# Moving a 50 MB zero fill, the weight splits and the scatter quotas of a one-core encoder layer

**Profiler page.** One profiled execution on the slowest core, in us unless ns is written; L12 is line 12 of the kernel. 1 busy time (PEld: TensorE's weight loads), 2 busy tenths in 40 slices (PEclk: granted clock), 3 DMA queues, 4 the chain that ended last, 5 costly groups with the idle time before them and its releaser, 6 DMA issues. The chain is left out here.

```text
span 3781.4 us, 47421 instructions
## 1 busy us (share of the span) xinstructions
PE 3369.7 (89%) x16719; PEld 2864.2 (76%) x16719; DVE 2618.3 (69%) x4637; ACT 1100.3 (29%) x2170; POOL 1839.8 (49%) x1390
## 2 busy tenths in 40 slices
PE   5997789799989989999997999969988886979898
PEld 4996654344679989999997998958777775767666
DVE  4911744444339889999995777758777767979895
ACT  2321223344322211111112222224333333433343
POOL 4877033400000001788885778858878873333320
PEclk8998868888899999999998999989999998999999
DMA  5798269800311135555555999989999988999995
GB/s 189 289 364 309 88 282 420 324 23 1 106 53 44 38 114 176 170 169 172 176 174 188 352 349 357 366 311 347 322 325 321 318 297 332 394 387 395 393 383 180
DMA packets 281862, 945.34 MB, mean 250 GB/s; under 512 B 54432, under 2 KB 155936, under 8 KB 218688
## 3 DMA queue, kind: packets, MB, share of 16 engines
q1 hardware_dynamic: 193728, 498.58, 37.7%
q0 software_dynamic: 86208, 437.73, 30.8%
q10 hardware_dynamic: 1728, 6.49, 0.4%
HBM read 742.76 MB, written 199.45 MB: 249 GB/s over the span
## 5 line engine op out<-in xcount | busy, mean ns | idle before, releaser
L1586 POOL DMA_INDIRECT scratch_gates<-routes_merged,routes_at x768 | 1024.2, 1334 | 626.4 <-DVE routes_merged L1818 364.2
L2044 PE MATMUL val_acc<-n_hi 128*128 128x512 f32 x1536 | 623.6, 406 | 165.1 <-DVE n_lo L2079 160.9
L2046 PE MATMUL val_acc<-n_hi,n_lo 128*128 128x512 f32 x1536 | 612.8, 399 | 0.0
L2045 PE MATMUL val_acc<-n_lo,n_hi 128*128 128x512 f32 x1536 | 612.7, 399 | 0.0
L1633 POOL DMA_INDIRECT sparse_rows<-in_uv_rows,routes_at x256 | 370.0, 1445 | 403.2 <-DVE mixed L1667 344.6
L1644 DVE CUSTOM_DVE_ANT_0 sparse_rows<-sparse_rows,mixed 128x1024 f32<-128x1024 f32 x288 | 350.3, 1221 | 230.3 <-DMA sparse_rows<-in_uv_rows,routes_at 208.8
L2044 PEld LDWEIGHTS val_acc<-n_hi 128*128 128x128 f32 x1536 | 297.7, 194 | 264.6 <-DVE n_lo L2068 179.6
L123 PE MATMUL route_hidden<-n_hi,route_u_both 128*128 128x384 f32 x1280 | 432.5, 338 | 11.6 <-DMA route_u_both<-scratch_u_split 11.6
L124 PE MATMUL route_hidden<-n_lo,route_u_both 128*128 128x384 f32 x1280 | 434.3, 339 | 0.0
L125 PE MATMUL route_hidden<-n_hi,route_u_both 128*128 128x384 f32 x1280 | 432.8, 338 | 0.0
L1667 DVE SCALAR_TENSOR_TENSOR mixed<-sparse_rows,sparse_coef,mixed 128x1024 f32<-128x1024 f32 x288 | 364.1, 1281 | 21.9 <-ACT sparse_coef L1658 21.9
(11 more groups left out here) (292 smaller groups left out, 6284.5 us busy)
## 6 DMA issues: line engine op xcount, KB each, us to landing
val_v_raw<-in_v_rows SPq DMA_DIRECT2D x256, 512.0 KB, 6.3
route_u_both<-scratch_u_split SPq DMA_DIRECT2D x80, 1024.0 KB, 5.6
scratch_u_split<-inproj_u_both POOLq DMA_DIRECT2D x54, 1024.0 KB, 5.3
scratch_gates<-gate POOLq DMA_DIRECT2D x32, 1536.0 KB, 79.6
val_gate<-scratch_gates SPq DMA_DIRECT2D x256, 192.0 KB, 6.3
val_coef<-scratch_hidden SPq DMA_DIRECT2D x256, 192.0 KB, 7.0
scratch_hidden<-route_hidden_out SPq DMA_DIRECT2D x160, 192.0 KB
mixed<-in_peer_u POOLq DMA_DIRECT2D x54, 512.0 KB, 6.3
```

The lines of the kernel that those rows point to most:

```text
L1586: pool.indirect_dma_start(self.t["gates"].rearrange("c r (l o) -> (c r l) o", o=1), bass.IndirectOffsetOnAxis(ap=self.routes.at[:, i, slot ...
L2044: nc.tensor.matmul(out, c_hi[:, s, tok], v_hi[:, s, to], start=(j == 0), stop=False)
L2045: nc.tensor.matmul(out, c_hi[:, s, tok], v_lo[:, s, to], start=False, stop=False)
L2046: last = nc.tensor.matmul(out, c_lo[:, s, tok], v_hi[:, s, to], start=False, stop=(j == KEYS - 1))
```

**Old kernel.**

| | before |
|---|---|
| median of three runs | 3776.85 us (3775.64 to 3788.5) |
| profiled execution | 3783.17 us |
| span of its profile | 3781.4 us |
| TensorE busy | 3369.7 us (89%) |
| VectorE busy | 2618.3 us (69%) |
| GpSimd busy | 1839.8 us (49%) |
| bytes read and written | 945.34 MB, mean 250 GB/s |

**Reference program.**

```python
def peer_rows(xr, wq, k1, k2, u_tab, v_tab):
    ...
    best, flat = lax.top_k(cand, PEER_TOPK)
    ...
    expert = row * N_KEYS + col
    gate = jax.nn.softmax(best, axis=-1)
    u_sel = jnp.take(u_tab, expert, axis=0)
    act = jax.nn.gelu(jnp.einsum('lhkd,ld->lhk', u_sel, xr).astype(f32), approximate=False)
    coef = (gate * act).astype(xr.dtype)
    return jnp.einsum('lhk,lhkd->ld', coef, jnp.take(v_tab, expert, axis=0))
```

**Modification.** The zero fill moves from GpSimd's program in attention (32 transfers of 128 rows of 3072 values) to its program in retrieval (96 transfers of 128 rows of 1024 values); the wait for it moves to the head of GpSimd's program in routing. The input projection splits 40 tiles in place of 54, attention 40 in place of 26, and in attention GpSimd issues the loads and stores of them, which SyncE did. Merging takes one instruction for each of the 128 slots of a tile, in place of 24 instructions over 2048 values. The quotas of indirect writes go from 320 to 350 by the end of routing, and from 460 to 500 by the end of hidden.

```diff
-ZERO_COLS = 3072
+ZERO_COLS = 1024
...
-CHUNK_SLOTS = 16
-CHUNKS_OF = HK // CHUNK_SLOTS
+SAME_ROWS = 8
...
-SCATTER_FROM, ROUTE_SCATTERS = 17, 320
-HIDDEN_SCATTERS = 460
+SCATTER_FROM, ROUTE_SCATTERS = 17, 350
+HIDDEN_SCATTERS = 500
...
-FIRST_SPLITS = 54
+FIRST_SPLITS = 40
@@ attention_phase, SyncE
-                presplit.load(sp, 0)
-                for j in range(presplit.tiles):
-                    if j + 1 < presplit.tiles:
-                        presplit.load(sp, j + 1)
-                    presplit.store(sp, j)
                 for p in range(2, PAIRS):
                     sp.wait_ge(pv_done, 4 + JN * (p - 1))
                     inputs.load(sp, p, p % 2)
@@ attention_phase, GpSimd
-                nc.gpsimd.memset(zeros, 0.0).then_inc(zeros_cleared, 1)
-                pool.wait_ge(zeros_cleared, 1)
-                gates = t["gates"].rearrange("c r l -> (c r l)").rearrange("(a p f) -> a p f", p=P, f=ZERO_COLS)
-                for a in range(ZERO_DMAS):
-                    pool.dma_start(gates[a], zeros).then_inc(zeroed, 16)
+                presplit.load(pool, 0)
                 for j in range(presplit.tiles):
+                    if j + 1 < presplit.tiles:
+                        presplit.load(pool, j + 1)
                     presplit.split(pool, j)
+                    presplit.store(pool, j)
@@ retrieval_phase, GpSimd
+                nc.gpsimd.memset(zeros, 0.0).then_inc(zeros_cleared, 1)
+                pool.wait_ge(zeros_cleared, 1)
+                gates = t["gates"].rearrange("c r l -> (c r l)").rearrange("(a p f) -> a p f", p=P, f=ZERO_COLS)
+                for a in range(ZERO_DMAS):
+                    pool.dma_start(gates[a], zeros).then_inc(zeroed, 16)
@@ Scatter.issue
-                pool.wait_ge(self.routes.merged_ready, CHUNKS_OF * (i + 1))
+                pool.wait_ge(self.routes.merged_ready, HK * (i + 1))
@@ routing_phase
-        same = sb("same", [P, 2, CHUNK_SLOTS, HK])
+        same = mixed[:, 1, :SAME_ROWS * HK].rearrange("p (s k) -> p s k", s=SAME_ROWS)
...
             def _(pool):
+                pool.wait_ge(zeroed, 16 * ZERO_DMAS)
                 for j in range(EARLY_ROUTE):
                     scatter.issue(pool, route_scatters[j])
...
-                    wide = [P, CHUNK_SLOTS, HK]
-                    for c in range(0, CHUNKS_OF, 2):
-                        pair = [(u, slice((c + u) * CHUNK_SLOTS, (c + u + 1) * CHUNK_SLOTS)) for u in range(2)]
-                        if i or c:
-                            dve.wait_ge(routes.merged_ready, CHUNKS_OF * i + c)
-                        for u, slots in pair:
-                            last = nc.vector.tensor_tensor(same[:, u], expert[:, i].unsqueeze(1).to_broadcast(wide),
-                                                           expert[:, i, slots].unsqueeze(2).to_broadcast(wide), ALU.is_equal)
-                        link(last)
-                        for u, slots in pair:
-                            last = nc.vector.tensor_tensor(same[:, u], same[:, u], routes.gate[:, i].unsqueeze(1).to_broadcast(wide), ALU.mult)
-                        link(last)
-                        for u, slots in pair:
-                            nc.vector.tensor_reduce(routes.merged[:, i, slots], same[:, u], AX.X, ALU.add).then_inc(routes.merged_ready, 1)
+                    for slot in range(HK):
+                        row = same[:, slot % SAME_ROWS]
+                        if i or slot >= SAME_ROWS:
+                            dve.wait_ge(routes.merged_ready, HK * i + slot - SAME_ROWS + 1)
+                        nc.vector.scalar_tensor_tensor(row, expert[:, i], expert[:, i, slot:slot + 1], routes.gate[:, i],
+                                                       ALU.is_equal, ALU.mult,
+                                                       accum_out=routes.merged[:, i, slot:slot + 1]).then_inc(routes.merged_ready, 1)
```

More of the change, by code:

```diff
@@ L814, in load, with attention_phase @@
                      t["past_v"][bass.ds(p, 1)].rearrange("a p b d -> (a p) (b d)")).then_inc(landed, 16)
-def attention_phase(nc, consts, t, inputs, mixed, zeros, raw, zeroed):
+def attention_phase(nc, consts, t, inputs, mixed, raw):
     jobs = attention_jobs()
@@ L837, in attention_phase @@
         const_landed = sem("const_landed")
-        cleared, zeros_cleared = sem("cleared"), sem("zeros_cleared")
+        cleared = sem("cleared")
         scaled, v_turned, v_copied = sem("scaled"), sem("v_turned"), sem("v_copied")
@@ L1261, in held, with retrieval_phase @@
     dve.sem_inc(passed, 1)
-def retrieval_phase(nc, t, x_hi, x_lo, w_q, keys, top_v, top_i):
+def retrieval_phase(nc, t, x_hi, x_lo, w_q, keys, top_v, top_i, zeros, zeroed):
     with phase(nc, "retrieve") as (sb, ps, sem, blk):
@@ L1285, in retrieval_phase @@
         pairs = HALVES // 2
+        zeros_cleared = sem("zeros_cleared")
         with blk as block:
@@ L1674, in spread_evenly, with routing_phase @@
     return [total * (i + 1) // steps - total * i // steps for i in range(steps)]
-def routing_phase(nc, consts, t, x_hi, x_lo, top_v, top_i, routes, scatter):
+def routing_phase(nc, consts, t, x_hi, x_lo, top_v, top_i, routes, scatter, mixed, zeroed):
     with phase(nc, "route") as (sb, ps, sem, blk):
@@ L1697, in routing_phase @@
         route_scatters = [0] * SCATTER_FROM + spread_evenly(ROUTE_SCATTERS, EARLY_ROUTE - SCATTER_FROM)
-        def dense_at(q):
-            return q // CHUNKS_OF, q % CHUNKS_OF * CHUNK_SLOTS
         with blk as block:
@@ L2152, in build @@
             ssd_phase(nc, consts, (ssm_norm_w, d_skip), head_vec, dt_raw, conv, gate, t, mixed, prefetch)
-            zeros = gate[:].rearrange("p z t -> p (z t)")[:, :ZERO_COLS]
             raw = conv[:].rearrange("p c t -> p (c t)")[:, :2 * D].rearrange("p (s k m) -> p s k m", s=2, m=P)
[L2155 to L2159, removed]
+            attention_phase(nc, consts, t, inputs, mixed, raw)
         mixers.close()
@@ L2171, in build @@
                 top_i = tops.enter_context(nc.sbuf_tensor("top_i", [P, TILES, HALVES, TOPK], F32))
-                retrieval_phase(nc, t, n_hi, n_lo, t["w_q"], t["keys"], top_v, top_i)
-                routing_phase(nc, consts, t, n_hi, n_lo, top_v, top_i, routes, scatter)
+                retrieval_phase(nc, t, n_hi, n_lo, t["w_q"], t["keys"], top_v, top_i, mixed[:, 0, :ZERO_COLS], zeroed)
+                routing_phase(nc, consts, t, n_hi, n_lo, top_v, top_i, routes, scatter, mixed, zeroed)
             sparse = Sparse(nc, late, t, routes, mixed)
```

**Forecast.** The prediction gave each phase its own limit; gains of 20 + 14 + 48 less losses of 8 + 3 + 12 made 59 us off 3777 us, so 3718 us, range 3670 to 3762 us.

**Effect.** The kernel now needs 1.7% less time.

The changed kernel takes 3718.84 us (median of four runs, 3709.96 to 3722.36), against 3782.68 us for the kernel before (its three runs above and a fourth of 3789.7 us): a ratio of 0.9828, with a 95% interval of 0.9807 to 0.985. The span of its profile is 3720.5 us, that of before 3781.4 us: 60.9 us less.

What follows compares the result with a forecast made beforehand.

Steps and rivals of the forecast that it cites:

- Input projection, forecast 20 us gained: End of the input projection: it waits for the splits, not TensorE; fourteen fewer remove most of ScalarE's 26.7 us wait, about 20 us gained.
- Attention, forecast 14 us gained: Attention: with GpSimd issuing the splits, the third head pair's load goes out a pair earlier, removing TensorE's wait; 14 us gained.
- Retrieval, forecast 8 us lost: Retrieval: the 50 MB of zeros cover about 145 us and query weights come in later for seven heads' halves; 8 us charged.
- Routing, forecast 3 us lost: Routing: TensorE is full, so faster merging does not shorten it; the 30 further writes about fit; 3 us charged.
- Hidden, forecast 12 us lost: Hidden: 10 more writes with GpSimd saturated at 59 issues in 100 us; 12 us charged.
- the forecast's own bound of 17: Hidden: the most that the 10 more writes were said to cost, up to 17 us.
- First value pass, forecast 48 us gained: First value pass: GpSimd paces it; 40 writes fewer are 65 us, cut to 48 because DMA and TensorE are nearly full.
- the forecast's strongest contrary case: Whole kernel: retrieval starved by 40 us, routing overrun by 40, value pass gives only 10; 3825 us; slower given 0.05.

**Why the prediction was right, term by term.**

The forecast was 3718 us and the time is 3718.84 us, but the terms were less exact than the sum, and that the two meet within 1 us is luck. The forecast took 59 us off a kernel of 3777 us; the medians are 64 us apart, the two traces 61 us.

Main cause: the gate writes are issued by GpSimd one at a time, and GpSimd paces the first value pass. The change takes 40 writes out of that pass, 30 of them into routing and 10 into hidden, and the pass went from 638.8 to 587.5 us. GpSimd was taken up by its issues and the 0.3 us gaps between them for 601 of the 638.8 us, and for 549 of the 587.5 us after. Hidden, which GpSimd paces too, gave 22.9 us back for its ten more writes. With the old quotas back and all else as changed the kernel took 3746.81 us, so the quotas are worth 28 us net; with the new quotas alone, in the kernel before, it took 3777.17 us, so they are worth nothing without the rest of the change, of which the traces point to the shorter merging instructions.

The other large part is the end of the input projection, which waited for GpSimd's weight splits: with 54 splits there again in place of 40 the kernel took 3740.46 us, 21.6 us more. The 7 us of routing, and scatter between runs, make up the rest of the 64 us between the medians.

- **Input projection, forecast 20 us gained: held.** The reason given was that the phase ends with the splits and not with TensorE. ScalarE's wait at the barrier went from 26.7 to 3.7 us, and the scan starts 23.2 us earlier.
- **Attention, forecast 14 us gained: did not show.** The step taken was that TensorE's 14.7 us of waiting for the third head pair's cached values would be time gained once their load no longer queued behind the splits' stores. The load does go out early (605 us in place of 743 us) and that wait is gone, but TensorE now stands idle for 9.9 us at the same place, the turn of its loop over pairs, for nothing that the profile names. All five kernels with the early load show such idle time there, 8.2 to 9.9 us. The queues that load instructions moved packets at that turn (four between 718 and 729 us after, three between 735 and 748 us before), so loading of code is a candidate, but no run tests it. From scan to retrieval the kernel before took 723.2 us, and 717.1 us in the run with only its quotas changed; with the early load and the same number of splits in attention as before it took 716.5 us, and with 40 splits 718.3 to 725.7 us over four kernels. So no gain can be told from the scatter.
- **Retrieval, forecast 8 us lost: nothing lost** (260.8 and 261.0 us). The step taken was that the query weights come in later beside the 50 MB of zeros. They did, 8.4 us after their issue (median) in place of 3.6, but TensorE's busy time and the length stayed. With the zeros back in attention the kernel took 3718.6 us: the move is free either way.
- **Routing, forecast 3 us lost: 6.6 us gained.** The forecast held that TensorE alone sets the length, so that faster merging does not shorten it. TensorE's tiles do take 677 us in both traces, but before the change GpSimd's last write, at 2042 us, came after TensorE's last tile at 2038 us, and hidden began 14.6 us after that tile. With faster merging the 350 writes ended at 1954 us, TensorE's last tile came at 2012 us, and hidden began 7.8 us after it; with the old quotas and faster merging routing was as short (684.4 us). So faster merging did shorten routing, by 7 us. What was underrated is how much it speeds up GpSimd: the writes' pitch fell from 1.72 to 1.45 us. The forecast's reason for a faster GpSimd was that VectorE falls idle; the traces show it already while VectorE is still merging, where a write takes 1.06 us in place of 1.90 to 2.33. With the new quotas alone, in the kernel before, routing was longer by 34 us.
- **Hidden, forecast 12 us lost: 22.9 us lost in the trace.** That GpSimd paces hidden was right, the size was not. GpSimd has 252 issues in 460.1 us before and 262 in 483.0 after, 1.83 and 1.84 us each, so ten writes are some 18 us, and the forecast's own bound of 17 should have been taken whole. Four kernels with 150 writes in hidden took 472.4 to 486.1 us there, two with 140 took 460.1 and 464.9: on average 17 us apart, so some 6 of the 22.9 us may be scatter. With 400 in place of 350 writes by the end of routing, 50 fewer in hidden, hidden was shorter by 73 us, at 409.7 us.
- **First value pass, forecast 48 us gained: 51.3 us.** Forty writes at the pitch of 1.62 us were 65 us, and the forecast took 17 off because the DMA engines and TensorE were nearly full. The size was near enough; the reason is not shown. GpSimd stayed taken up (549 of 587.5 us), and its time per issue rose from 1.66 to 1.70 us.

So an attention gain of 11 us that did not come and 11 us more lost in hidden were made good by routing (10 us better than forecast), retrieval (8 us), and 3 us each in the input projection and the first value pass. Of the forecast's strongest contrary case, that the zeros starve retrieval and the writes overrun TensorE's tiles in routing, the second half is real: the overrun was 45 us with the new quotas and the long merging instructions, and it is absent with the short ones at 350 writes.

**What to carry to other kernels.**

Where small transfers are issued one by one by an engine, count the issues per stretch and divide: a stretch whose length over issues stays nearly the same when the count changes (1.83 and 1.84 us in hidden, 1.66 and 1.70 us in the first value pass) is likely paced by the issuer. Moving issues to a stretch where the issuer has time left then gains up to that time for each, and less as other limits come near: 1.28 us a write in the first value pass, and 73 us for 50 writes in hidden before TensorE and the DMA engines held it. Price the destination too: the room in routing was not there with the long merging instructions on VectorE, and 400 writes in place of 350 overran it by 17 us even with the short ones. A wait removed on paper needs a look at what else stands at that place: in attention 14.7 us of waiting for a load went, 9.9 us of idle time stood there after, and the stretch was not measurably shorter.

**What the runs showed of the hardware.**

- **A long two-input instruction on VectorE holds up GpSimd's issue of an indirect write.** Beside TENSOR_TENSOR instructions of two inputs of 2048 values (2.29 us) a write takes 1.90 to 2.33 us in the rows read, beside a one-input TENSOR_REDUCE of the same length 0.97 us, and beside two-input SCALAR_TENSOR_TENSOR instructions of 128 values, started every 0.27 us, 1.06 us. The operation is not what differs: in hidden before the change, beside SCALAR_TENSOR_TENSOR instructions of 1024 values (1.28 us), a write at 2100.8 us took 2.06 us, and the writes there averaged 1.35 us, so the same hold-up is part of the 1.83 us an issue. The Trainium skill, in "SBUF — State Buffer", section "Who interferes with whom", states that a VectorE instruction with two inputs in SBUF contends with a GpSimd instruction that reads SBUF, and that the shared port pair is an exclusive lock; the traces fit that, and show that the writes pay for the length of the single instruction. The same section of the Trainium skill tells of a probe in which `tensor_tensor` did not stall a DMA; for these indirect writes the times above show that it does, and they decide here.
- **Hidden was bound by the issuing engine while the DMA engines had room.** With 150 writes in it the DMA share was 0.89 and 329 GB/s, with 100 writes 0.99 and 388 GB/s. The Trainium skill names this case in "Perfetto Trace Analysis", section "What "DMA-bound" means": the sequencer that issues the transfers can be the limit; the two runs agree.
- **An accumulated output costs a second instruction.** Each merging step is followed by a read of the accumulator of 105 ns, but it overlaps the next step, and steps start every 0.27 us. So the 768 steps hold VectorE for some 210 us, where the 144 long instructions before took 323 us (107.9 + 107.9 + 107.5), and VectorE's busy time in routing fell by 112 us (614.0 to 502.1). The freed time on VectorE became waiting: 146 us in 7 waits for ScalarE's exponentials, which the program places at fixed tiles of TensorE, against 26.9 us before.
- **50 MB of writes beside retrieval cost it nothing**: with the DMA engines busy throughout 146 us of it (396 GB/s), it took 261.0 us for 260.8.
